# Products of the constant ones tile, with unread results, issued by TensorE ahead of some twenty of its waits

**Profiler page.** The page is one execution under the profiler, slowest core; times in us unless marked ns, Lnnn a source line. Parts: engine busy times, 40 slices in busy tenths (PEclk is TensorE's granted clock), DMA queues, the critical chain, the costliest instruction groups (busy, mean ns, idle before and its releaser), DMA issues.

```text
span 3490.1 us, 38493 instructions
## 1 busy us (share of the span) xinstructions
PE 3246.4 (93%) x15304; PEld 2552.4 (73%) x15304; DVE 2050.2 (59%) x2723; ACT 1274.4 (37%) x1880; POOL 401.0 (11%) x436
## 2 busy tenths in 40 slices
PE   8988888999899999889999999898878989999998
PEld 7755565778677787567888887685566768888877
DVE  5555546555454545668777664676564677777334
ACT  2554425442433414463332323413424443323123
POOL 1001000020301203020000002340011310000012
PEclk9999999999999999989999999999988999999999
DMA  6210100212402121132223434422064332224233
GB/s 151 48 39 8 49 25 25 62 49 61 62 27 75 43 67 55 37 124 94 85 80 102 137 110 133 131 78 82 1 92 136 107 122 85 85 73 154 97 118 103
DMA packets 344883, 280.31 MB, mean 80 GB/s; under 512 B 52129, under 2 KB 313729, under 8 KB 344417
## 3 DMA queue, kind: packets, MB, share of 16 engines
q1 hardware_dynamic: 322480, 196.30, 19.7%
q0 software_dynamic: 22224, 81.56, 7.2%
HBM read 221.46 MB, written 52.82 MB: 79 GB/s over the span
## 4 chain that ended last, share of the span: by engine, by line
PE 72%; DVE 11%; ACT 7%; issue 5%; DMA 3%; POOL 1%; SPq 0%; ACTq 0%; DVEq 0%; POOLq 0%
PE PS L356 40%; PE PS L2186 12%; PE PA L2186 7%; PE PS L853 2%; PE PB L1602 2%; PE PA L864 1%; DVE WL L325 1%; DMA DEC<-ssd_decay_sums 1%; DVE XL L1865 1%; PE PA L396 1%; PE PB L876 1%; ACT PP L964 1%; DMA WS<-in_ffn_w_out_dram 1%; DVE XST L657 1%; PE PA L1596 1%
## 5 line engine op out<-in xcount | busy, mean ns | idle before, releaser
L356 PE MATMUL PS<-XH,WH 128*128 128x512 f32 x1744 | 613.5, 411 | 52.9 <-DVE WL L325 27.1
L356 PE MATMUL PS<-XL,WH 128*128 128x512 f32 x1744 | 585.0, 395 | 0.0
L356 PE MATMUL PS<-XH,WL 128*128 128x512 f32 x1744 | 583.1, 393 | 0.0
L318 ACT ACTIVATE WH<-WS 128x1024 fp32r<-128x1024 f32 (+1 forms) x235 | 231.8, 990 | 896.3 <-PE PS L356 855.2
L356 PEld LDWEIGHTS PS<-XH,WH 128*128 128x128 f32 x1744 | 331.6, 191 | 154.7 <-DVE WL L325 33.3
L356 PEld LDWEIGHTS PS<-XL,WH 128*128 128x128 f32 x1744 | 333.6, 191 | 71.3 <-issue 2.2
L356 PEld LDWEIGHTS PS<-XH,WL 128*128 128x128 f32 x1744 | 332.4, 191 | 70.9
L325 DVE TENSOR_TENSOR WL<-WS,WH 128x1024 fp32r<-128x1024 f32 (+1 forms) x235 | 272.4, 1160 | 190.2 <-ACT WH L318 189.9
L356 PE MATMUL PS<-TQH,WH 128*128 128x512 f32 x448 | 162.8, 398 | 9.0 <-DVE WL L325 8.3
L356 PE MATMUL PS<-TQL,WH 128*128 128x512 f32 x448 | 160.9, 394 | 0.0
L356 PE MATMUL PS<-TQH,WL 128*128 128x512 f32 x448 | 160.7, 393 | 0.0
(11 more groups left out here) (652 smaller groups left out, 6135.3 us busy)
## 6 DMA issues: line engine op xcount, KB each, us to landing
RAW<-in_ffn_w_in_dram SPq DMA_DIRECT2D x36, 1024.0 KB, 5.7
WS<-in_ffn_w_out_dram SPq DMA_DIRECT2D x48, 512.0 KB, 4.1
WS<-in_ssd_w_in_dram SPq DMA_DIRECT2D x40, 512.0 KB, 3.9
DEC<-ssd_decay_sums SPq DMA_DIRECT2D x32, 512.0 KB, 3.8
WS<-in_ffn_w_in_dram SPq DMA_DIRECT2D x32, 512.0 KB, 3.9
TQF<-ffn_hidden POOLq DMA_DIRECT2D x14, 1024.0 KB, 7.6
x_residual<-ACC POOLq DMA_DIRECT2D x6, 2048.0 KB, 7.8
WS<-in_w_mix_in_dram SPq DMA_DIRECT2D x22, 512.0 KB, 3.9
```

What stands on the lines that cost most here:

```text
L318: nc.scalar.activation(WH[:, s, 0:cols], WS[:, s, 0:cols], ACT.Copy).then_inc(W_HI[s], 1)
L356: last = nc.tensor.matmul(PS[s][0:width, c], w[:, s, k * width:(k + 1) * width], x[:, k, c], start=(k == 0 and j == 0), stop=(k == kt - 1 ...
```

**Old kernel.**

| | before |
|---|---|
| median of 3 runs (lowest to highest) | 3488.97 us (3487.61 to 3493.29) |
| profiled execution, its span | 3490.1 us |
| TensorE busy (PE), share of the span | 3246.4 us, 93% |
| VectorE (DVE) | 2050.2 us, 59% |
| ScalarE (ACT) | 1274.4 us, 37% |
| GpSimd (POOL) | 401.0 us, 11% |
| mean granted clock of TensorE | 0.965 |
| TensorE's share of the chain that ended last | 72% |

**Task.**

```python
x = _layernorm(DN_ALPHA * x + _rglru_mla_layer(x, ...), ab_ln_g[j], ab_ln_b[j])
x = _layernorm(DN_ALPHA * x + _ssd_layer(x, ...), ssd_ln_g[j], ssd_ln_b[j])
h = rms_norm(x, ffn1_pre_g[l])
x = x + 0.5 * rms_norm(swiglu(h, ffn1_w_in[l], ffn1_w_out[l]), ffn1_post_g[l])
h = rms_norm(x, mix_pre_g[l])
q, k, v, u = jnp.split(h @ w_mix_in[l], ...)
mixed = jnp.concatenate([dilated_attention(q, k, v), s5_mixer(u, ...)], axis=-1) @ w_mix_out[l]
x = x + rms_norm(mixed, mix_post_g[l])
h = rms_norm(x, ffn2_pre_g[l])
x = x + 0.5 * rms_norm(swiglu(h, ffn2_w_in[l], ffn2_w_out[l]), ffn2_post_g[l])
```

**Patch.** A helper issues n products of ONES (stationary) with ONES read twice over (256 columns) into a PSUM region; nothing reads the results. It is called ahead of waits of TensorE in the places below, 165 products in one execution. In five places another wait stands ahead of the products, so that they begin once the bank is free.

```diff
--- before.py
+++ after.py
@@ -336,6 +336,11 @@
             n += 16 * (KR_DMAS - 1)
         return n if i is None else n + i * (8 * per)
 
+    def keep_busy(bank, n):
+
+        for _ in range(n):
+            nc.tensor.matmul(bank[:, 0:2 * P].rearrange("p (r c) -> p r c", r=2), ONES[:], ONES[:].unsqueeze(1).broadcast_to([P, 2, P]), start=True, stop=True)
+
     def half(h):
         return slice(0, SEQ) if h is None else slice(h * HALF, (h + 1) * HALF)
 
@@ -1169,6 +1174,9 @@
         for c in FIRST_ORDER:
             if c in (0, 2):
                 b = KR_BLOCK - 1 if (KR_BLOCK - 1) % 2 == c // 2 else KR_BLOCK
+                if b == KR_BLOCK:
+                    pe.wait_ge(RG_SCALAR, rg_gated(3))
+                    keep_busy(PA, 9)
                 pe.wait_ge(PS_READ[c // 2], times(b))
             project(pe, 0, c)
         pe.wait_ge(WKVL, 16)
@@ -1245,6 +1253,7 @@
             load_block(sp, B_OUT + m, w_ab_out[:, :, m * P:(m + 1) * P])
 
     def out1_tensor(pe):
+        keep_busy(PA, 8)
         for m in range(KT):
             block_products(pe, B_OUT + m, HH, HL, after=(lambda k: pe.wait_ge(X_OK, TT + k + 1)) if m == 0 else None)
 
@@ -1303,6 +1312,7 @@
 
     def ln_tensor(pe, turn, name):
         sq0 = NORM[name][1]
+        keep_busy(PA, 4)
         pe.wait_ge(LN_VECTOR, LN_TURN * turn + MSUM + 1)
         for h in range(2):
             nc.tensor.matmul(PB[:, half(h)], ONES[:], T[2][:, half(h)], start=True, stop=True).then_inc(MROW, 1)
@@ -1369,6 +1379,7 @@
             for b in (B_DT, first):
                 pe.wait_ge(W_LO[b % 2], times(b))
                 pe.wait_ge(PS_READ[b % 2], times(b) - 1)
+            keep_busy(PS[B_DT % 2], 5)
             for h in range(2):
                 late = KT // 2 * h
                 for k in range(KT + late):
@@ -1547,6 +1559,9 @@
             if ahead:
                 ssd_in(pe, g + 1, 1)
                 ssd_in(pe, g + 1, 2)
+            else:
+                pe.wait_ge(SGATED, 4 * g + 4)
+                keep_busy(PB, 14)
             for m in range(KT):
                 block_products(pe, SSD_AT[g, "out", m], YGH, YGL, kt=4,
                                after=(lambda k: pe.wait_ge(SYGL, 4 * g + k + 1)) if m == 0 else None)
@@ -1595,6 +1610,8 @@
                 pe.wait_ge(SXDD, 7 * g + c + 1)
                 nc.tensor.matmul(PA[:, HALF:HALF + GW], BTOK[:, c], XDD[c % 2][:], start=True, stop=True).then_inc(SST, 1)
                 ssd_gate_part(pe, g, c + 1)
+            else:
+                keep_busy(PA[:, HALF:], 6)
             pe.wait_ge(SMR, n + 1)
             if c:
                 pe.wait_ge(SYT_OK, n)
@@ -1959,6 +1976,8 @@
             post_rows(pe, u, 1)
             pre_rows(pe, u, 0)
         if j == 6:
+            if u == 2:
+                keep_busy(PA, 9)
             pre_rows(pe, u, 1)
 
     def head_vector(dve, u, j):
@@ -2197,12 +2216,18 @@
                     block_products(pe, b, XH, XL, h=h, ks=range(0, 2))
                     pre_rows(pe, 0, 0)
                     block_products(pe, b, XH, XL, h=h, ks=range(2, KT))
+                    pe.wait_ge(RSTD, NORM["ln2"][0] + 2)
+                    keep_busy(PA, 15)
                 else:
+                    if turn and h == 0 and j == MIX_HEAD:
+                        pe.wait_ge(P_RSTD, 2 * u)
+                        keep_busy(PA, 12)
                     block_products(pe, b, XH, XL, after=x_half_ready(pe, u, h) if j == 0 else None, h=h)
                 if h == 0:
                     head_tensor(pe, u, j)
         quads_tensor(pe, turn, b0)
         pe.wait_ge(SNAP, 6 * (QUADS * turn + QUADS - 1) + 4)
+        keep_busy(PS[1], 6)
         for part in range(2):
             for m in range(KT):
                 block_products(pe, out_block(b0, part, m), Rows(part, "hi"), Rows(part, "lo"), kt=FFN_PARTS[part],
@@ -3046,6 +3071,8 @@
             h, pair = k // 2, pairs[k // 2]
             if k % 2 == 0:
                 pe.wait_ge(S5_COPIES, S5KC + 2 * h + 2)
+                if k == 0:
+                    keep_busy(PA, 11)
                 pe.wait_ge((UD, S5TOE)[h], (16, 0)[h] + 16 * S5_T)
             pe.wait_ge(S5_RESULTS, S5V + k + 1)
             for t in range(4):
@@ -3060,10 +3087,18 @@
                                                 start=False, stop=(ri == 1))
                         if t == 3 and ri == 1:
                             last.then_inc(S5_PRODUCTS, 1)
+        pe.wait_ge(S5_COPIES, S5YC + 4)
+        keep_busy(PA, 8)
         pe.wait_ge(S5_COPIES, S5YC + 8)
         for m in range(4):
-            block_products(pe, B_GLU + m, ZH, ZL, kt=4, after=(lambda k: pe.wait_ge(S5_RESULTS, S5YZ + 2 * k + 2)) if m == 0 else None)
+            block_products(pe, B_GLU + m, ZH, ZL, kt=4, after=(lambda k: glu_input(pe, k)) if m == 0 else None)
+        keep_busy(PA, 8)
         tail_tensor(pe, 2, XH, XL, KT, lambda k: pe.wait_ge(S5_RESULTS, MIXL + k + 1))
+
+    def glu_input(pe, k):
+        if k in (2, 3):
+            keep_busy(PA, (9, 5)[k - 2])
+        pe.wait_ge(S5_RESULTS, S5YZ + 2 * k + 2)
 
     def s5_sync(sp):
         wg = ins["w_glu_2"][0].rearrange("(k p) c -> p k c", p=P)
```

**Estimate beforehand.** TensorE was taken to bound the kernel (busy 93%, 72% of the chain that ended last). Savings of 40 and 8 us, less 14 us back, net 34 us: 3489 - 34 = 3455 us, range 3438 to 3474 us.

**After the run.** New time over old: 0.9953, so close to no change.

| | before | after |
|---|---|---|
| median of 4 runs (lowest to highest) | 3488.29 us (3485.72 to 3493.29) | 3471.25 us (3470.41 to 3481.21) |
| profiled execution, its span | 3490.1 us | 3471.82 us, 3470.2 us |
| TensorE busy (PE) | 3246.4 us, 93% | 3274.8 us, 94% |
| mean granted clock of TensorE | 0.965 | 0.982 |

The ratio is 0.9953, 95% interval 0.9941 to 0.9965: 16.4 us faster (12 to 21 us). The forecast was 34 us. The granted clock has two levels, so a mean of c over a span s means (1 - c) x 2 x s at the lower one: 244 us before, 125 us after. 119 us of the lower clock went, and only 16 us of time with them. It is not that these 119 us lay in waits: without the added products TensorE was busy for 3201.8 us in the profiled execution after the change and for 3246.4 us before it, 45 us less, and the span of the two executions differs by 20 us.

A forecast was written before the change was run, and what follows sets the result against it.

The forecast's parts named there:

- The clock falls in the waits, and products in them keep it up: At TensorE's waits, as at the third norm (4.90 us): clock drops follow idle stretches; added products fill them, 1.9 us lost each.
- One product costs 0.43 us, and they end before the operand comes: In the filled waits: a 256-column product takes 0.43 us at the upper clock; eight fill 3.4 of 4.7 us.
- 1.9 us in each of 21 places, 40 us, and 8 us more for the longest low stretches, with only 14 us given back: Whole kernel: savings at about 21 places and in longer low stretches, less remaining drops and overruns, net 34 us.
- the forecast's 48 us: Whole kernel: TensorE's predicted saving before anything is given back, 40 us at about 21 places plus 8 us for longer low stretches.
- the 8 us that the forecast added for longer low stretches: At the four scan ends and the S5 part: longer stretches at the lower clock may add 8 us.
- About 120 us of full-speed time is missing: Whole kernel: mean granted clock 0.965 means about 3.5% of 3490 us is missing, part of it while TensorE is idle.
- The slower case named in the forecast: Clock falls anyway, added products run at 0.85 us, 140 us against about 95 us of waits: about 3520 us; slower: 0.08.

**Why the forecast had the mechanism and twice the size.**

In this part the lead of a kernel at some product is the time at which the product starts in the trace before, less the time at which it starts in that kernel's trace.

**The cause of the gain.** The kernel became 16.4 us faster (ratio 0.9953, interval 0.9941 to 0.9965) because TensorE's clock is at its lower level for less time behind a few waits where TensorE itself sets the time of what follows: in 24 us around the end of the first SSD scan the mean granted clock was 0.79 before and 0.93 after. Five of 21 places, the wait for the decay inputs and the ends of the four SSD scans, carry most of it: with only their 32 products the kernel was 13.6 us faster (ratio 0.9961, 0.9949 to 0.9974). With 70 products in eight other waits and none in these it was 2 us faster by the middle of the interval, and perhaps no faster at all (0.9994, 0.9984 to 1.0004).

**"The clock falls in the waits, and products in them keep it up": right in the main.** The forecast read this from products 0.42 us apart behind a wait of 4.90 us, and 0.23 us apart later. Mean granted clock went from 0.965 to 0.982; at the ends of the first three scans it still falls, for a shorter time. With all 165 products at their places but 16 instead of 256 columns wide, clock (0.966) and time (0.9996) were those of before, so the array's work did it and nothing else about the instructions. The Trainium skill, "TensorE: Matmul & The Clock Gate", section "What's actually happening", says that "the default state is throttled, and activity releases the throttle". These runs agree: 0.982 with the wide products, 0.966 with the narrow ones.

**"One product costs 0.43 us, and they end before the operand comes": the price right, the fit not everywhere.** They took 0.43 us. But the forecast took it for granted that each of 21 places has a wait. Ahead of the output blocks of both feed-forward layers there was none: the trace before has the next product 0.23 us behind the last. Six added products cost 2.4 us there, about 2 us net in each layer, 4 us in all. With these two groups and the five products ahead of the SSD input blocks left out, those steps were gone from the trace; the ratio of that kernel, 0.9941 (0.9927 to 0.9955), agrees but is not clear of the whole change's. At the output blocks of the first layer the clock had fallen by the time that the eight products ran; they took about 0.8 us each and passed the end of their wait by 1.9 us, which was made up 10 us later.

**"1.9 us in each of 21 places, 40 us, and 8 us more for the longest low stretches, with only 14 us given back": this is the step that failed.** What TensorE was to save by itself came out near the forecast's 48 us: its own products, without the added ones, were busy for 3201.8 us in place of 3246.4, 45 us less. But the span of these two executions is only 20 us shorter, so 25 us went into longer waits and into added products that had no wait, and by all the runs only 16.4 us were gained. The forecast counted what TensorE saves as if TensorE alone set the time behind nearly every wait. In several places another engine hands it the next operands tile by tile, and the faster TensorE only waits for the next. At the last SSD output blocks it now waits 0.6 to 0.7 us for the second and the third tile, and the lead is 16.7 us on either side; at the output blocks of the first layer and of the mixer it does not grow either (1.3 and 18.7 us). In the S5 part the lead rose from 16.2 to 23.8 us and fell to 16.7 us in two longer waits, for VectorE and then for ScalarE. At the third norm 2.0 us won behind one group went into the wait for GpSimd's part of the norm ahead of the next. The eight waits that were tested together in one kernel (the 70 products above) brought 2 us where eight times 1.9 would be 15 us, although the lower clock lasted 35 us less. The size of 1.9 us was also high there: in seven of them TensorE's own products took 0.8 to 2.4 us less, but the lead rose by 0.5 to 1.5 us on the spot.

**What held more than forecast.** At 1.9 us the decay inputs and the scan ends would give 9.5 us, and a part of the 8 us that the forecast added for longer low stretches. They gave 2.8 us and, one by one, 2.4, 3.0, 2.7 and 2.0 us, 12.9 us in all: the lower clock lay there over short products whose result another engine needs for the next thing TensorE waits for, and in one scan end the eight small products that end the scan went from 3.65 to 1.97 us.

**"About 120 us of full-speed time is missing" was no measure of what can be had.** 119 us less at the lower clock are at most 60 us of full-speed work; TensorE's own products took 45 us less, and the kernel 16.4 us. Busy shares mislead here too: TensorE's rose from 93% to 94% while the kernel got faster, since the added products count as busy and a product at the lower clock counts for twice its time. The Trainium skill, "Perfetto Trace Analysis", section "Identifying the Most-Contended Engine", says that the busy share of the matmul row is not a good measure of how near a kernel is to its limit, there because matmuls are pipelined. These traces agree that it is not: 93% hid 244 us at half the clock.

**The slower case named in the forecast did not come.** It had the clock fall all the same and the added products run at 0.85 us; nearly all ran at the upper level (all but some seven of 165). The waits that it set against them, about 95 us, are 81 us in the trace before, over the 18 of 21 places that have one.

**What to carry to other kernels.**

Unread products in a wait of TensorE can pay where the clock falls in it, but only where TensorE's own work is what the next engines wait for. Before adding them, look behind each wait: if the products there are released tile by tile by another engine, a faster array will only wait for the next tile. And look for the wait itself in the trace, since a group put where the operands are ready is paid in full (2.4 us for six products of 256 columns). Here 32 of 165 products gave most of the gain.

**What the runs showed of the hardware.**

- The same waits filled with products 16 columns wide, in place of 256, left the clock as if nothing had been added (mean 0.966 against 0.982, and 0.965 before).
- Once the clock has fallen, the fillers run at the lower rate too: eight products are recorded with 6.63 us at the first output blocks and 3.61 us at the decay inputs, so a filler that comes late can overrun its wait.
- Where the clock falls differs from run to run also in code that is the same: single stretches moved by up to 3.6 us between two executions, and the kernel with 32 added products spread over 15 us. Differences of a few microseconds between two traces of this kernel are not the change until their place shows it.
